# Fetching the weights of a recurrent decoder trunk in pairs of units, 2 MB a transfer, through a ring of eight slots

## The chip, the cores and the metric

The kernel runs on all 8 cores of one Trainium2 chip. Each core has TensorE (PE), VectorE (DVE), ScalarE (ACT), GpSimd (POOL), SyncE (SP) and 16 DMA engines. The metric is the device time in microseconds of the slowest core, as a median over runs.

## The reference

One inference step of one decoder layer, for a prompt of 256 tokens and 8 sample sequences of 4 tokens, which share all weights. All of it is in float32.

```python
h = rmsnorm(x, norm_pre)
p = split_cols(h @ w_in)                 # 2048 -> the inputs, gates, queries of five branches
oa = s5_branch(p["a_x"], ...)            # diagonal complex state space, scan over time, GLU
ob = hgrn2_branch(p["b_q"], p["b_f"], p["b_i"], ...)      # gated linear attention, 8 heads
oc = gla_branch(p["c_q"], p["c_k"], p["c_v"], p["c_r"], ...)
od = rglru_branch(p["d_x"], ...)         # short convolution, block gates, scan over time
oe = mem_attend(p["e_q"], mem_k, mem_v)  # attention into 256 memory tokens
branches = [o * silu(gate) for o, gate in ...]            # each 1024 wide
pb   = [branch @ w_branch[n]]            # 1024 -> 2048, five times
gate = sigmoid(h @ w_merge)              # 2048 -> 5 x 2048
x = x + rmsnorm(sum(gate * pb) @ w_out, norm_post)
```

## The kernel before

Each core owns 32 of the prompt's tokens and one sample sequence, 36 rows. What a recurrence needs from earlier tokens it computes itself, over all 260 tokens. So every core reads all weights once, some 270 MB, from HBM.

The weights are cut into 263 **units** of 1 MB: 128 partitions by 2048 float32, 8 KB a partition. There are two large kinds. An *own* unit is the moving operand of products with the core's own 36 rows (8 matmul records for each unit). A *past* unit is the stationary operand of products with all 260 tokens; ACT and DVE first split it into a high and a low part (w_hi, raw_lo), and PE then makes 48 matmuls of it. The other units belong to the memory attention; three of them (eks, kc, vc) come from tensors of their own.

The order of everything is one list, SCHEDULE, made by the function schedule(): units, and between them the steps of the branches (E attention, A the S5 scan, D the RG-LRU, H the two linear attentions). STREAM is the list of its units. Every engine goes through SCHEDULE in order. PE waits at each unit for its landing and counts the semaphore units_done up behind it. ACT splits a past unit up to AHEAD = 3 units before PE comes to it, so it waits for that landing earlier.

The units go through a ring, the tile raw with SLOTS = 8 slots. SP issues them in order, each into its slot as soon as PE is done with the unit that lay there, and each slot has its own semaphore:

```python
for u, (kind, name, part, parts) in enumerate(STREAM):                    # line 572
    if u >= SLOTS:
        sp.wait_ge(units_done, u - SLOTS + 1)
    sp.dma_start(raw[:, u % SLOTS], ... t["w"][u]).then_inc(landed[u % SLOTS], 16)
```

Other transfers run on queues of their own beside it. SP first loads x. POOL loads parameters, the memory tokens, states, and stores results. ACT stores the new memory keys and values (out_mem_v at line 839, out_mem_k at line 844, 128 KB each, 1 KB a partition). All further work on the tiles that share memory with kv_out and its neighbours waits for both stores on the semaphore kv_stored: ACT at line 862 (the first step of the S5 branch), POOL at line 689, DVE at line 1191.

Units are numbered from 0 here. Unit 91 is the first of the D branch's inputs (dx0), units 92 to 99 are its gate, units 139 to 141 belong to the merge gates of branch C, unit 142 is the first of the GLA keys (ck0), and units 247 to 262 are w_out.

Of the kernel before, what the change touches and what calls it, by code (L numbers as in the profile page):

```python
# [25 lines left out]
P = 128  # L26
# [18 lines left out]
UNIT = 2048  # L45
SLOTS = 8
# [221 lines left out]
KC, VC = ("unit", "kc", "kc", 0, 1), ("unit", "vc", "vc", 0, 1)  # L268
STREAM = [item[1:] for item in SCHEDULE if item[0] == "unit"]
N_UNITS = len(STREAM)  # L270

# [88 lines left out]
def build(nc, t):  # L362
    ctx = ExitStack()
    with ctx:
        def sb(name, shape, stack=ctx, dt=F32):
            return stack.enter_context(nc.sbuf_tensor(name, shape, dt))
# [3 lines left out]
        def S(name):  # L370
            if name not in sems:
                sems[name] = ctx.enter_context(nc.semaphore(name))
            return sems[name]
# [3 lines left out]
        raw = sb("raw", [P, SLOTS, UNIT], x_st)  # L377
# [121 lines left out]

        ps = ctx.enter_context(nc.psum_tensor("ps", [P, 8, 512], F32))  # L500

        landed = [S(f"landed{s}") for s in range(SLOTS)]
        units_done = S("units_done")
        side_done = {b: S(f"side_done{b}") for b in (5, 6, 7)}
        side_free = {b: S(f"side_free{b}") for b in (5, 6, 7)}
# [39 lines left out]
        def wait_turn(eng, name):  # L545

            eng.wait_ge(S("turn_taken"), TURN[name] + 1)
# [8 lines left out]
        def parts_of(u):  # L556

            slot = u % SLOTS
            return [(2 * SPLIT_NO[u] + a, raw[:, slot, cs], raw_lo[:, slot, cs]) for a, cs in enumerate((slice(0, UNIT // 2), slice(UNIT // 2, UNIT)))]
# [7 lines left out]
        @block.sync  # L567
        def _(sp):
            for q in range(4):
                ks = slice(4 * q, 4 * q + 4)  # L570
                sp.dma_start(h[:, ks], t["x"][:, ks]).then_inc(S(f"x_landed{q}"), 16)
            for u, (kind, name, part, parts) in enumerate(STREAM):
                if u >= SLOTS:
                    sp.wait_ge(units_done, u - SLOTS + 1)
                sp.dma_start(raw[:, u % SLOTS], t[kind] if kind in ("eks", "kc", "vc") else t["w"][u]).then_inc(landed[u % SLOTS], 16)
            for p in range(2):
                sp.wait_ge(S("y_ready"), p + 1)
                sp.dma_start(t["out_y"][:, p], y[:, p]).then_inc(S("y_stored"), 16)
            sp.wait_ge(S("y_stored"), 32)
# [148 lines left out]
        def _(act):  # L728
            link = Chain(act, S("act_steps"))

            def f(out, in_, func, sem, **kw):
                act.activation(out, in_, func, **kw).then_inc(S(sem) if isinstance(sem, str) else sem, 1)  # L732
# [228 lines left out]

            def split(u):

                act.wait_ge(landed[u % SLOTS], (u // SLOTS + 1) * 16)
                for n, w, _ in parts_of(u):
                    if n >= 2:
                        act.wait_ge(*(units_done, SPLIT[n // 2 - 1] + 1) if n % 2 else (S("halves_done"), n // 2))
                    f(w_hi[:, n % 2], w, ACT.Copy, "high")
# [10 lines left out]
            for place, item in enumerate(SCHEDULE):  # L979
# [4 lines left out]
                elif item[0] == "unit":  # L984
                    _, kind, name, part, parts = item
# [458 lines left out]
        def _(pe):  # L1444
            def mm(out, a, b, start=True, stop=True):
                return pe.matmul(out, a, b, start=start, stop=stop)  # L1446

            def claim(item):

                for b in banks_of(item):  # L1450
                    if SIDE[item, b]:
                        pe.wait_ge(side_free[b], SIDE[item, b])
# [13 lines left out]
            def own_unit(slot, name, part, parts):  # L1466
                rows, ready = own_rows(name)
                if part == 0:
                    pe.wait_ge(*ready)
                    n = OWN_TURN[name]  # L1470
                    if n >= 2:
                        pe.wait_ge(*taken(OWN_ORDER[n - 2]))
                width = HALF // 2 if name == "cq" else HALF
                n = UNIT // (2 * width)
                w = raw[:, slot].rearrange("p (k j c) -> p k j c", k=n, j=2)
                for k in range(n):
                    kt = part * n + k
                    for j in range(2):
                        ins = mm(own_bank(name)[ROWS * j:ROWS * j + ROWS, 0:width], rows[:, kt], w[:, k, j], kt == 0, kt == parts * n - 1)
                return ins  # L1480

            def past_unit(u, name):

                n = PAST_TURN[name]
                if n == 0:
                    pe.wait_ge(S("h_lo"), 4)
                if n >= 2:
                    pe.wait_ge(S("past_taken"), n - 1)
                out = past_bank(name)[:, 0:T]
                for half, (_, _, w) in enumerate(parts_of(u)):  # L1490
                    high, low = w_hi[:, half].rearrange("p (k c) -> p k c", c=P), w.rearrange("p (k c) -> p k c", c=P)
                    pe.wait_ge(S("low"), 2 * SPLIT_NO[u] + half + 1)
                    for j in range(KT // 2):
                        k = KT // 2 * half + j
                        mm(out, high[:, j], h_hi[:, k], k == 0, False)
                        mm(out, high[:, j], h_lo[:, k], False, False)
                        ins = mm(out, low[:, j], h_hi[:, k], False, k == KT - 1)
                    if half == 0:
                        ins.then_inc(S("halves_done"), 1)
                return ins  # L1500

            def unit(u, item):
                _, kind, name, part, parts = item
                slot = u % SLOTS
                pe.wait_ge(landed[slot], (u // SLOTS + 1) * 16)
                claim(item)
                first = item[:3] + (0,) + item[4:]
                if kind == "own":
                    ins = own_unit(slot, name, part, parts)
                elif kind == "past":  # L1510
                    ins = past_unit(u, name)
                elif kind == "ek":

                    b = banks_of(first)[0]
                    if part == 0:
                        wait_turn(pe, "eq")
                    w = raw[:, slot].rearrange("p (h c) -> p h c", h=HEADS_E)
                    for hd in range(HEADS_E):
                        own = slice(32 * hd, 32 * hd + 32)
                        ins = mm(ps[own, b], q_of["eq"][:, 2 * hd + part, 0:OWN_P], w[:, hd], part == 0, part == 1)  # L1520
                elif kind == "kc":

                    w = raw[:, slot].rearrange("p (k m) -> p k m", m=N_MEM)
                    for d in range(2):
                        for hd in range(HEADS_E):
                            own = slice(32 * hd, 32 * hd + 32)
                            ins = mm(ps[own, 5, N_MEM:2 * N_MEM], q_of["eq"][:, 2 * hd + d, OWN_P:ROWS], w[:, 2 * hd + d], d == 0, d == 1)
                elif kind == "vc":

                    w = raw[:, slot].rearrange("p (m h d) -> p m h d", m=2, d=HD)  # L1530
                    for m in range(2):
                        for hd in range(HEADS_E):
                            own = slice(32 * hd, 32 * hd + 32)
                            ins = mm(ps[own, 5, N_MEM:2 * N_MEM], pT[:, 2 + m, own], w[:, m, hd], m == 0, m == 1)
                elif kind == "ev":

                    if part == 0:
                        wait_freed(pe, ("E", "pmT", 3), 7)
                    w = raw[:, slot].rearrange("p (k h c) -> p k h c", k=2, h=HEADS_E)
                    for k in range(2):  # L1540
                        kt = 2 * part + k
                        for hd in range(HEADS_E):
                            own = slice(32 * hd, 32 * hd + 32)
                            mm(ps[own, 5, 0:HD], pmT[:, kt, own], w[:, k, hd], kt == 0, kt == KT - 1)
                        for hd in range(HEADS_E):
                            own = slice(32 * hd, 32 * hd + 32)
                            ins = mm(ps[own, 6, 0:HD], mT[:, kt, 0:OWN_M], w[:, k, hd], kt == 0, kt == KT - 1)
                else:
                    w = raw[:, slot].rearrange("p (k c) -> p k c", k=KT)
                    for k in range(KT):  # L1550
                        ins = mm(ps[:, 7, 0:N_MEM], w[:, k], mT[:, k], k == 0, k == KT - 1)
                ins.then_inc(units_done, 1)
# [261 lines left out]
def layout(x):  # L1814
# [6 lines left out]
    units = {"glu": moving(g["s5_w_glu"])}  # L1821
# [15 lines left out]
    for name in ("eks", "kc", "vc"):  # L1837
# [5 lines left out]
    states = lambda a: a.reshape(STATES, P, *a.shape[1:]).swapaxes(0, 1)  # L1843
    flat = lambda a: a.reshape(-1, *a.shape[2:])
    shared = {
        "w": np.stack([units[name][part] for _, name, part, _ in STREAM]),
        "norms": np.stack([tiles(g["norm_pre"]), tiles(g["mem_norm"])], 1),
        "const": constants(),
        "cols": np.concatenate([tiles(g["gla_norm"]), tiles(g["hg_norm"]), tiles(g["hg_norm"]), tiles(g["gla_b_up"])], 1),
# [64 lines left out]
```

## Time and profile before

| what | value |
|---|---|
| median of 3 runs | 939.03 us (938.94 to 941.65) |
| the profiled execution | 938.87 us |
| its span, slowest core (core 1) | 937.0 us; the eight cores 931.7 to 937.0 |
| busy, core 1 | PE 811.2 us, DVE 447.4, ACT 256.7, POOL 158.1 |
| DMA, core 1 | 289.20 MB, mean 309 GB/s |
| weight transfers | 263 of 1024 KB, median 12.1 us from issue to landing |

All rows below are of core 1, the slowest, and in microseconds from its span's start unless they say ns. The span is the time from the first to the last instruction; the execution's own time is 1.9 us longer. Busy time of PE counts modelled ends of matmuls, so a busy PE is not one at its peak. The DMA share is the mean busy share of the 16 DMA engines. PEclk is the granted clock of TensorE as a part of full speed.

### The profile page before, as it was taken

How to read it: one execution, taken by the hardware profiler on the slowest of the kernel's cores; microseconds unless marked ns; L12 is line 12 of the kernel's file. 1: busy time of each engine (PE TensorE's matmuls, PEld its weight loads, DVE VectorE, ACT ScalarE, POOL GpSimd, SP SyncE). 2: the span in 40 equal slices, each digit the busy share in tenths (PEclk: the TensorE clock that was granted, in tenths of full speed). 3: DMA queues.
4: the chain of work that ended last, by engine and by line, in shares of the span. 5: the costliest groups of instructions: out<-in, count | busy, mean ns of one | idle time of the engine just before them, and what ended most of it. 6: DMA issues, size and time to landing. Idle time of an engine off the chain costs nothing.

```text
span 937.0 us, 12543 instructions; the slowest of 8 cores (931.7 to 937.0 us)
## 1 busy us (share of the span) xinstructions
PE 811.2 (87%) x5120; PEld 484.1 (52%) x5120; DVE 447.4 (48%) x839; ACT 256.7 (27%) x379; POOL 158.1 (17%) x353
## 2 busy tenths in 40 slices
PE   2779898978867679799998999999999999999875
PEld 1247554843223234267652776775676756774321
DVE  2823214129999999356760325422426542462300
ACT  3512211110010010154651243322217323552000
POOL 3254203704655550000001000000000000000000
PEclk9989999978987779889998999999999999999999
DMA  9999999978987986999999999997899979999996
GB/s 275 330 338 342 338 339 332 329 248 266 324 287 238 325 273 239 327 343 343 323 345 340 341 326 344 298 298 261 289 319 341 343 246 318 314 308 306 303 331 218
DMA packets 41672, 289.20 MB, mean 309 GB/s; under 512 B 4912, under 2 KB 5232, under 8 KB 7568
## 3 DMA queue, kind: packets, MB, share of 16 engines
q1 hardware_dynamic: 38736, 278.45, 89.6%
q0 software_dynamic: 2592, 9.71, 3.2%
q8 instruction: 40, 0.66, 0.3%
q10 hardware_dynamic: 288, 0.26, 0.1%
q14 instruction: 16, 0.13, 0.1%
HBM read 285.41 MB, written 2.98 MB: 308 GB/s over the span
## 4 chain that ended last, share of the span: by engine, by line
PE 58%; DMA 19%; DVE 17%; ACT 3%; issue 2%; SPq 0%; DVEq 0%; ACTq 0%
PE ps L1446 56%; DMA raw<-in_w 18%; DVE a_t L1011 5%; DVE a_t L1026 4%; DVE raw_lo L1017 1%; ACT w_hi L732 1%; DMA out_mem_k<-kv_out 1%; DVE a_t L1014 1%; DVE a_t L1017 1%; DVE a_wb L1023 1%; PE ps L1734 1%; DVE a_h L1014 1%; ACT L732 1%; ACT a_wb L732 0%; DVE a_tab L1023 0%
## 5 line engine op out<-in xcount | busy, mean ns | idle before, releaser
L1446 PE MATMUL ps<-raw,h_own 128*64 128x512 f32 (+1 forms) x1152 | 277.4, 624 | 19.6 <-DMA raw<-in_w 12.8
L1446 PE MATMUL ps<-h_hi,w_hi 128*128 128x260 f32 x704 | 204.8, 291 | 14.1 <-DVE raw_lo L1017 14.0
L1017 DVE TENSOR_TENSOR raw_lo<-raw,w_hi 128x1024 fp32r<-128x1024 f32 x88 | 105.2, 1236 | 205.7 <-ACT w_hi L732 205.6
L1446 PE MATMUL ps<-h_lo,w_hi 128*128 128x260 f32 x704 | 200.7, 285 | 0.0
L1446 PE MATMUL ps<-h_hi,raw_lo 128*128 128x260 f32 x704 | 200.2, 284 | 0.0
L1446 PEld LDWEIGHTS ps<-raw,h_own 128*64 128x64 f32 x1152 | 80.0, 144 | 170.7 <-issue 143.5
L1446 PEld LDWEIGHTS ps<-h_hi,w_hi 128*128 128x128 f32 x704 | 134.3, 191 | 43.2 <-issue 43.0
L1446 PEld LDWEIGHTS ps<-h_hi,raw_lo 128*128 128x128 f32 x704 | 134.4, 191 | 0.0
L1446 PEld LDWEIGHTS ps<-h_lo,w_hi 128*128 128x128 f32 x704 | 134.2, 191 | 0.1
L732 ACT ACTIVATE w_hi<-raw 128x1024 fp32r<-128x1024 f32 x88 | 87.8, 1048 | 46.3 <-DMA raw<-in_w 46.3
L1446 PE MATMUL ps<-raw,shelf 128*64 128x512 f32 x256 | 58.9, 599 | 1.5 <-issue 1.5
L589 POOL TENSOR_TENSOR a_p<-a_tab,st_turn 128x8 f32<-128x8 f32 (+6 forms) x112 | 56.5, 525 | 4.4
L1446 PE MATMUL ps<-raw,late 128*64 128x512 f32 (+1 forms) x176 | 38.7, 581 | 13.2 <-DMA raw<-in_w 12.3
L1026 DVE TENSOR_TENSOR_SCAN a_t<-st_mag,a_t 128x256 f32<-128x256 f32 x64 | 45.6, 773 | 0.6
L589 POOL TENSOR_TENSOR a_tab<-a_p 128x4 f32<-128x4 f32 (+6 forms) x112 | 44.4, 418 | 4.4
L732 ACT ACT_TABLE_LOAD x29 | 37.2, 1283 | 16.6 <-PE ps L1446 11.6
L852 ACT ACTIVATE late<-a_tab,st_turn 128x256 f32<-128x256 f32 x32 | 13.6, 497 | 102.0 <-POOL a_tab L589 102.0
L1011 DVE TENSOR_TENSOR a_t<-ps,a_tab 128x1024 f32<-128x1024 f32 x32 | 37.7, 1219 | 5.0 <-PE ps L1446 4.7
L1446 PE MATMUL ps<-a_us,a_wb 128*128 128x16 f32 x32 | 7.4, 352 | 36.5 <-DVE a_us L1011 35.7
L1446 PEld LDWEIGHTS ps<-raw,shelf 128*64 128x64 f32 x256 | 17.3, 136 | 30.4 <-issue 29.2
L586 POOL DMA_DIRECT2D out_hg_p<-g_v x2 | 1.5, 756 | 181.5 <-DVE g_v L1023 181.5
L1446 PEld LDWEIGHTS ps<-raw,late 128*64 128x64 f32 (+1 forms) x176 | 11.1, 134 | 39.6 <-DMA raw<-in_w 23.8
(289 smaller groups left out, 757.0 us busy)
## 6 DMA issues: line engine op xcount, KB each, us to landing
raw<-in_w SPq DMA_DIRECT2D x260, 1024.0 KB, 12.1
late<-in_x SPq DMA_DIRECT2D x4, 520.0 KB, 7.3
mem<-in_mem POOLq DMA_DIRECT2D x2, 1024.0 KB, 17.7
raw<-in_kc SPq DMA_DIRECT2D x1, 1024.0 KB, 21.0
raw<-in_vc SPq DMA_DIRECT2D x1, 1024.0 KB, 18.3
raw<-in_eks SPq DMA_DIRECT2D x1, 1024.0 KB, 13.9
a_tab<-in_d_w POOLq DMA_DIRECT2D x1, 1024.0 KB, 13.4
gates<-in_a_c POOLq DMA_DIRECT2D x1, 512.0 KB, 10.4
```

Source lines behind the costliest of these rows:

```text
L586: pool.dma_start(dst, src).then_inc(S(name), 16)
L589: return pool.tensor_tensor(out, a, b, op)
L732: act.activation(out, in_, func, **kw).then_inc(S(sem) if isinstance(sem, str) else sem, 1)
L852: ins = act.activation(a_sin[:, :, s], a_tab[:, i % 2, :, s, 0:SEQ // 2], ACT.Copy, scale=st_turn[:, TURNS - 1, 1, 4 * i + s:4 * i + s + 1])
L1011: return dve.tensor_tensor(out, a, b, ALU.mult)
L1014: return dve.tensor_tensor(out, a, b, ALU.add)
L1017: return dve.tensor_tensor(out, a, b, ALU.subtract)
L1023: return dve.scalar_tensor_tensor(out=out, in0=a, scalar=s, in1=b, op0=op0, op1=op1)
L1026: return dve.tensor_tensor_scan(out, a, b, 0.0, ALU.mult, ALU.add)
L1446: return pe.matmul(out, a, b, start=start, stop=stop)
L1734: ins = pe.transpose(ps[0:e - a, b, q * P:(q + 1) * P], past(q, a, e), ident)
```

## The change

Units 2n and 2n + 1 are fetched by one transfer of 2 MB into two neighbouring slots. The weights in HBM are laid out by pairs: for each of the 128 partitions the two units' 8 KB stand side by side, a row of 16 KB. The ring still has 8 slots, now as 4 pairs with 4 semaphores. SP issues a pair when PE is done with both units that lay in its slots. PE and ACT wait for a unit with the count at which its whole pair has landed (LANDED). A pair that contains one of eks, kc and vc is fetched as two transfers of 1 MB on one semaphore, and both must have landed as well; unit 262 is fetched alone.

```diff
+PAIRS = SLOTS // 2
+ALONE = ("eks", "kc", "vc")
+
+
+LANDED = []
+_counts = [0] * PAIRS
+for _n in range(0, N_UNITS, 2):
+    _two = STREAM[_n:_n + 2]
+    _counts[_n // 2 % PAIRS] += 16 * (len(_two) if any(_unit[0] in ALONE for _unit in _two) else 1)
+    LANDED += [_counts[_n // 2 % PAIRS]] * len(_two)
...
-        landed = [S(f"landed{s}") for s in range(SLOTS)]
+        landed = [S(f"landed{n}") for n in range(PAIRS)]
...
-            for u, (kind, name, part, parts) in enumerate(STREAM):
+            for u in range(0, N_UNITS, 2):
+                kinds, slot, got = [unit[0] for unit in STREAM[u:u + 2]], u % SLOTS, landed[u // 2 % PAIRS]
                 if u >= SLOTS:
-                    sp.wait_ge(units_done, u - SLOTS + 1)
-                sp.dma_start(raw[:, u % SLOTS], t[kind] if kind in ("eks", "kc", "vc") else t["w"][u]).then_inc(landed[u % SLOTS], 16)
+                    sp.wait_ge(units_done, u - SLOTS + len(kinds))
+                if any(kind in ALONE for kind in kinds):
+                    for n, kind in enumerate(kinds):
+                        src = t[kind] if kind in ALONE else t["w"][u // 2, :, n * UNIT:(n + 1) * UNIT]
+                        sp.dma_start(raw[:, slot + n], src).then_inc(got, 16)
+                elif len(kinds) == 2:
+                    sp.dma_start(raw[:, slot:slot + 2].rearrange("p n c -> p (n c)"), t["w"][u // 2]).then_inc(got, 16)
+                else:
+                    sp.dma_start(raw[:, slot], t["w"][u // 2, :, 0:UNIT]).then_inc(got, 16)
...
-                act.wait_ge(landed[u % SLOTS], (u // SLOTS + 1) * 16)
+                act.wait_ge(landed[u // 2 % PAIRS], LANDED[u])
...
-                pe.wait_ge(landed[slot], (u // SLOTS + 1) * 16)
+                pe.wait_ge(landed[u // 2 % PAIRS], LANDED[u])
...
-        "w": np.stack([units[name][part] for _, name, part, _ in STREAM]),
+        "w": np.stack([units[name][part] for _, name, part, _ in STREAM + STREAM[:N_UNITS % 2]]).reshape(-1, 2, P, UNIT).swapaxes(1, 2).reshape(-1, P, 2 * UNIT),
```

## Rows read from the trace of the kernel before

**Rows 1.** The page: DMA's busy tenths by slice; queues with packets, MB, share.

```profile
DMA  9999999978987986999999999997899979999996
...
q1 hardware_dynamic: 38736, 278.45, 89.6%
q0 software_dynamic: 2592, 9.71, 3.2%
...
q10 hardware_dynamic: 288, 0.26, 0.1%
```

**Rows 2.** The chain that ended last, in order of time: start, us, what.

```profile
96.46 15.56 DMA raw<-in_w
...
191.39 10.14 DMA out_mem_k<-kv_out
...
491.40 17.62 DMA raw<-in_w
...
885.12 20.44 DMA raw<-in_w
...
929.15 1.96 PE ps L1446 x8
```

**Rows 3.** Stretches: length, busy time and count by engine, PEclk, DMA share, GB/s.

```profile
30.60:112.00 81.40, 68.27 (x448) 44.22 (x448) 28.12 (x35) 24.32 (x35) 35.26 (x69) 0.96 1.00 341
...
191.40:201.60 10.20, 4.88 (x28) 2.00 (x24) 0.65 (x4) 0.00 (x1) 0.00 (x0) 0.84 1.00 330
...
364.40:515.80 151.40, 136.54 (x902) 76.52 (x903) 81.57 (x219) 57.18 (x92) 5.68 (x12) 0.94 0.98 331
515.80:864.50 348.70, 340.10 (x2352) 236.40 (x2346) 141.40 (x208) 125.74 (x166) 4.12 (x6) 1.00 0.94 311
864.50:929.10 64.60, 48.12 (x218) 15.77 (x214) 9.40 (x20) 3.78 (x7) 1.50 (x2) 1.00 0.94 309
```

**Rows 4.** Waits (us in total, times, longest), SP's own, and all landings of raw.

```profile
PEld ps L1446 <- DMA raw<-in_w: 44.8, 22, 4.7
...
SPq L575 <- PE ps L1446: 811.0, 255, 18.8
...
DMA to landing us min/median/max: 4.8/12.1/38.6
```

**Rows 5.** SP's issues counted: from 168.5 to the end, to 358, to 496.

```profile
169.00 738.91 SPq L575 DMA_DIRECT2D raw<-in_w  x215
...
169.00 188.75 SPq L575 DMA_DIRECT2D raw<-in_w  x51
...
169.00 326.16 SPq L575 DMA_DIRECT2D raw<-in_w  x95
```

**Rows 6.** The issue at 364.42 with us to landing; the stretch around it.

```profile
raw<-in_w SPq DMA_DIRECT2D x1, 1024.0 KB, 6.4
...
363.00:367.00 4.00, 4.00 (x26) 2.15 (x26) 3.90 (x8) 0.45 (x2) 0.00 (x0) 1.00 0.21 64
```

**Rows 7.** Single issues with us to landing: at 195.30, at 493.12, at 903.63.

```profile
raw<-in_w SPq DMA_DIRECT2D x1, 1024.0 KB, 11.3
...
raw<-in_w SPq DMA_DIRECT2D x1, 1024.0 KB, 19.4
...
raw<-in_w SPq DMA_DIRECT2D x1, 1024.0 KB, 23.0
```

**Rows 8.** What instructions on raw waited for, 526 to 864: us, times.

```profile
  ACT w_hi L732: 114.9, 26
  issue: 55.8, 199
```

**Rows 9.** Issues on other queues with KB and us to landing.

```profile
late<-in_valid POOLq DMA_DIRECT2D x1, 131.5 KB, 2.5
out_mem_v<-kv_out ACTq DMA_DIRECT2D x1, 128.0 KB, 8.2
```

**Rows 10.** GB/s in 40 slices of 400 to 490 us.

```profile
GB/s 382 346 331 302 353 328 371 350 331 342 350 328 357 353 331 317 342 346 346 360 335 350 328 346 339 350 346 240 284 302 368 328 339 339 368 350 328 320 339 379
```

## The prediction

> **What bounds the kernel now.** I began with the page's slices and queues: the weight queue (q1) takes 89.6% of the DMA engines' time, and they are over 90% busy in most slices [rows 1]. PE is busy 811 of 937 us, by the table above. So two resources are near their limits, and the time depends on which of them ends last in each stretch. The chain of waits in order of time tells that [rows 2]. Up to 112 us it runs through landings of weights, of which the last takes 15.56 us. At 191.39 it passes the store of out_mem_k (10.14 us), behind which the S5 scan stands, a chain on DVE. From 491.40 to 509.02 it is a landing again, then PE's own work, and from 885.12 on landings up to the last weight matmuls at 929.15. The table by stretch shows the same from the other side [rows 3]: DMA share 1.00 up to 112 us, 0.98 from 364.4 to 515.8, then 0.94 with PE busy for 340.1 of 348.7 us.
>
> Inside a stretch the ring decides. PE's weight loads waited for raw weights in 22 places, 44.8 us, and SP waited 255 times for PE to free a slot [rows 4]. A transfer lands 4.8 us after its issue at the least and 12.1 in the median [rows 4], since up to eight lie in the queue. So where the queue is never empty, a landing comes from the stream's rate and not from its own issue; where the ring had been full and the queue empty, the next issue sets everything behind it.
>
> **Part 1: the bytes.** The bytes are the same and so is the HBM traffic. Packets halve: q1 has 38,736 in 0.896 x 16 x 937 us, 347 ns for 7,188 B on average; q0 has 2,592 in 0.032 x 16 x 937 us, 185 ns for 3,746 B [rows 1]. A line through the two gives an estimate of 9 ns per packet beside the bytes. About 16,800 rows and 2,100 semaphore packets fall away, 18,900 x 9 ns / 16 = 10.6 us of engine time over the span. It counts only where landings lead: 81.4 + 151.4 + 64.6 = 297 us of 937 [rows 3], so 3.4 us. Upper bound of the gain 3.4, lower bound 0 (if what slows the packets is HBM and not the engine, time saved is waited). I take -1.5. SP issues half as often, which is worth nothing: SP waited 811.0 us for slots [rows 4].
>
> **Part 2: the coarser ring.** A pair is issued when both old units are done and may be used when both new ones have landed. While the queue holds work, a later issue costs nothing; after the first stretch of landings this covers everything to 364 us. The terms arise where it isn't covered.
>
> (a) *The empty queue at 364 us.* The last 215 issues start at 169.00, so the first of them is unit 48 of 263 (from 0); the 51 issues up to 357.75 us end with unit 98, and 99 follows at 364.42 [rows 5, 6]. Unit 99 landed after 6.4 us, near the least, and the DMA share from 363 to 367 was 0.21: the queue was empty [rows 6]. From there to 515.8 it is 0.98, so the stream that feeds 491 to 509 starts here. With pairs unit 98 waits for unit 91 as 99 does, and both start at 364.4. The stream has one more unit to carry: 1.05 MB at 331 to 341 GB/s, **+3.1 us**. Bounds: 2.5 (at 400 GB/s, above any stretch here) and 3.3.
>
> (b) *The first half waits for the second.* At 491.40 unit 140 is issued and lands at 509.02, where PE has waited for it; unit 141, issued at 493.12, takes 19.4 us, to 512.5 [rows 2, 7]. The count is 95 issues up to 495.16 us, the last of them unit 142 [rows 5]. Units 140 and 141 are a pair, so PE starts 140 at 141's landing: **+3.5 us**. What then stands in order on PE (the rest of 140, a transpose, 141, the low-rank step, the first ck unit) shifts by (a) + (b) = 6.6 us. Bounds 2.5 and 3.5; an own unit is 1.96 us at full clock [rows 2], so nothing of it is hidden by work that PE had ready. Behind it PE is the bound to 864 us and the shift stays.
>
> (c) *From 526 to 864.* Whoever works on raw waited for ACT or for its own sequencer in this stretch and never for a landing [rows 8]. Pairs land up to one unit later (3.1 us) and are issued up to one past unit later (48 matmuls, some 6 us). What hides it is a ring of eight in which DMA is 6% idle; if that cover is gone once or twice, it costs 3 us each. I take 0, upper bound 3.
>
> (d) *The end.* The last unit, 262, is alone; unit 261, issued at 903.63, landed after 23.0 us, at 926.66, and 260 is its pair [rows 7]. PE then has three units of 1.96 us to do: 932.5 instead of 931.1, **+1.4 us**. At 864 us the queue was nearly empty too, but there both parities meet the same issue within 2 us: 0, upper bound 2.
>
> **Part 3: other queues beside 16 KB rows.** out_mem_k is 128 KB on ACT's queue. ACT, POOL and DVE all wait for it at the start of the scan (lines 862, 689, 1191), which is on the chain [rows 2], and the scan is a chain itself, so each microsecond of it reaches 364 us and shifts the ring with it. out_mem_v took 8.2 us, out_mem_k 10.1 us beside a saturated weight queue (share 1.00 from 191.4 to 201.6); the 131.5 KB of in_valid, also rows of about 1 KB, took 2.5 us where weights were few [rows 3, 9]. The extra is 5.7 to 7.6 us. The queue q10 has 288 packets for both stores, 9 per engine each [rows 1]. If each waits for one weight packet (0.39 us with its semaphores left out: 0.896 x 16 x 937 / 34,432), that is 3.5 us; the measured extra is nearer to two. Doubled rows then add 3.5 to 7.6 us, cut where the weights run out: the unit issued at 195.30 landed 11.3 us later, at 206.6, 5.1 us after out_mem_k [rows 7]. Lower bound 0, if the hardware cuts the row in two packets. I take **+4.0 us**. The POOL loads of the start share in this, but the landings up to 112 us come from the sum of bytes: 0.
>
> The Trainium skill, "DMA: Bandwidth & Descriptors", section "Queues, rings and completion order", says that an engine takes turns between queues and drains a whole packet, typically of 9 to 17 descriptors, at each turn. By that rule a store's nine entries would go in one or two turns and doubled weight rows would add an estimated 0.4 to 0.8 us, a sum of 946 us; the extra of 5.7 to 7.6 us in the rows fits more turns than that.
>
> **Sum.** -1.5 + 3.1 + 3.5 + 0 + 1.4 + 4.0 = +10.5 us. The profiled execution took 938.87 us (span 937.0), so 949.4; against the median of 939.03 the same sum gives **949.5 us**. Low ends: -3.4 + 2.5 + 2.5 + 1.4 + 0 = +3.0. High ends: 3.3 + 3.5 + 3 + 1.4 + 2 + 5.1 = +18.3.
>
> **Rivals.** *Faster: 16 KB rows raise the stream's rate.* Its place is the 297 us led by landings, where each percent is 3.0 us. Without the -1.5 my terms are +12.0, so it must exceed 4.0% to break even and 5% to be faster by 0.3% (2.8 us). Slices of the stretch from 400 to 490 range from 240 to 382 GB/s around 339 [rows 10], so 360 (+6%) isn't excluded: -18 + 12 = -6, 933 us. PE's idle time caps it: 13 + 15 + 16 us in the three stretches [rows 3]. Against it: the share is already 1.00 and the 9 ns per packet explain 1%. The Trainium skill, "HBM Reference", section "Specifications (TRN2)", gives each of two cores on one HBM about 358 GB/s; by that page's figure 341 could rise by 5% at most, an estimate of -15 + 12, 936 us. The rows, 331 to 341 in the saturated stretches, lie under it.
>
> *No change to speak of: the small terms meet.* The store keeps its 10 us since its nine packets are found waiting behind other weights than today, the packets save the full 3.4, and (a) and (b) stand at their low ends: +3, 942 us or less. For it speaks only that each end is open by itself.
>
> *The change doesn't do what it says at the engines:* the 16 KB row is carried as two packets of 8 KB. Then part 1 and part 3 vanish and 3.1 + 3.5 + 1.4 = +8 remain: 947 us.
>
> *Slower still: the shorter ring runs empty in 526 to 864.* There a past unit needs its split ready before PE comes, so an even past unit that lands 3.1 us later can stall PE. From two such stalls of 3 us on it decides: 956 us. Against it: no wait at all before [rows 8].
>
> **How the numbers follow.** Chances: forecast 0.52, split rows 0.10, emptier ring 0.08, no change 0.13, faster 0.17. A measurement of this kernel tells about 0.3% from no change, 936.2 to 941.9 us. Slower by more than that: the first three, less 0.02 for the forecast's low end, 0.68; within it 0.15; faster 0.17. The forecast's own range is 942 to 957. The range that leaves 2 in 10 out reaches into the faster rival: **935 to 957**.
>
> **What the changed profile would show.** (a) one issue at about 364 us plus Part 3's shift, after a dip in DMA share, and the landings that end near 509 coming 3 us later than that shift; (b) PE's wait before the first mC1 unit near 513 to 520 longer by 3.5 us; (d) the last three units back to back; Part 3: out_mem_k at 13 to 15 us instead of 10.1. The rate shows in GB/s of the saturated stretches, 331 to 341 before. I am wrong if that rate exceeds 353, if out_mem_k keeps its 10 us, or if PE waits for raw between 526 and 864.

## The result and the profile after

| runs | kernel before | kernel after | ratio, 95% interval |
|---|---|---|---|
| first timing | 938.99 us (935.41 to 941.65) | 957.01 us (953.08 to 958.37) | 1.0181, 1.0148 to 1.0214 |
| again, beside the experiments | 938.61 us | 953.64 us (951.56 to 954.09) | 1.0148, 1.0111 to 1.0186 |

The change costs 14 to 18 us; the forecast was +10.5. Here and below the ratios leave out executions in which one die was granted a clock near 0.8 and that took 5 to 8% longer; the medians of two_of_1mb, issue_by_pairs, mixed_slots and half_slots_2, which hold one or two of them, would be 0.1 to 0.8 us lower without. The profiled execution of after, the shortest of its four, took 953.08 us, 14.2 more than that of before (938.87). Its slowest core is core 4 with 951.1 us; core 1, which all rows of before show, took 950.3. So the rows below are of core 1 again.

The page of the kernel after, its DMA slices and queues (packets, MB, share), which answers [rows 1]:

```profile
DMA  9999998984987986999999998887799979998996
GB/s 279 326 337 331 314 337 278 324 297 182 287 302 266 346 282 229 315 341 340 322 333 331 337 330 300 300 294 278 251 336 334 334 256 319 316 334 277 326 328 221
...
q1 hardware_dynamic: 20304, 278.44, 86.1%
q0 software_dynamic: 2592, 9.71, 3.5%
...
q10 hardware_dynamic: 288, 0.26, 0.1%
```

The packets of the weight queue halved, as the change says: the 16 KB row does go as one packet. The bytes are the same. The slice rates don't rise.

The chain of the kernel after that ended last, core 1 (start, us, what), beside [rows 2]:

```profile
99.02 15.14 DMA raw<-in_w
...
159.97 15.71 DMA raw<-in_w
...
198.25 12.97 DMA out_mem_k<-kv_out
...
355.97 18.47 PE ps L1464 x100
374.46 15.76 DMA raw<-in_w
...
506.95 14.88 DMA raw<-in_w
...
896.47 17.99 DMA raw<-in_w
...
919.86 19.13 DMA raw<-in_w
939.04 5.39 PE ps L1464 x24
```

Read it against [rows 2]. The store of out_mem_k takes 12.97 us instead of 10.14. The landing that ended at 509.02 ends at 506.95 + 14.88 = 521.83, and it is the pair 140 and 141. The last weight work is x24, three units together in 5.39 us, where x8, one unit of 1.96 us, stood alone.

Stretches of the kernel after, core 1: length, busy time and count by engine, PEclk, DMA share, GB/s, beside [rows 3]:

```profile
30.60:112.00 81.40, 68.05 (x432) 43.93 (x430) 29.53 (x37) 24.33 (x35) 37.81 (x72) 0.94 0.99 326
...
371.00:528.00 157.00, 137.21 (x890) 76.62 (x890) 81.90 (x220) 56.84 (x92) 5.68 (x12) 0.95 0.98 329
528.00:877.00 349.00, 340.29 (x2358) 236.68 (x2360) 141.40 (x208) 125.26 (x165) 4.12 (x6) 1.00 0.89 307
877.00:942.00 65.00, 50.24 (x220) 17.08 (x218) 9.40 (x20) 4.33 (x8) 1.50 (x2) 0.95 0.93 316
```

The middle is what it was: 349 us with PE busy for 340.3, where before had 348.7 and 340.1. The stretch ahead of it grew from 151.4 to 157 us, and from 30 to 112 us the rate is 326 GB/s instead of 341 with a share of 0.99. Core 1 is the worst in that; the mean of the eight cores went from 340.1 to 333.9.

What work on raw waited for from 540 to 877, core 1 (us, times), beside [rows 8]:

```profile
  ACT w_hi L750: 114.5, 26
  issue: 55.8, 199
```

No landing is among them. On the other seven cores there are at most 1.4 us of such waits in three places (core 2), so the shorter ring doesn't run empty there.

Forty slices from 355 to 400 us of the kernel after, and from 348 to 393 of the kernel before (both 1.1 us a slice, core 1):

```profile
DMA  9920000969992019899998989999699898899999
GB/s 408 408 117 15 0 0 0 233 262 437 393 451 87 0 29 262 364 364 350 379 306 277 313 269 306 342 248 350 218 328 306 313 393 277 339 346 306 346 339 371
```

```profile
DMA  9998900048999600489999989989999999999999
GB/s 371 328 277 320 408 36 0 0 58 364 408 408 335 269 36 0 87 313 400 444 291 335 255 240 306 328 255 291 328 364 342 342 335 357 335 353 320 331 375 284
```

Both have two holes and then a full queue. In before, the second hole ends with unit 99; in after it ends at 370.9 us with the pair 98 and 99, and there is one unit more to carry behind it.

**The delay by stage.** PE counts every unit done, so the traces give, unit by unit, how much later than in the profile before. The table has the mean of the eight cores, in us, split at six units: 49 is the last ahead of out_mem_k's store, 50 the first behind it, 91 ends the scan, 144 is the second GLA key, 240 lies near 870 us, 262 is the last. The other kernels are those of the next section.

| kernel | to 49 | store, 49 to 50 | scan, 50 to 91 | 91 to 144 | 144 to 240 | end, 240 to 262 | sum |
|---|---|---|---|---|---|---|---|
| after | -0.3 | +4.7 | -0.7 | +6.3 | +0.4 | +3.8 | +14.2 |
| after_again | -0.3 | +4.6 | -1.8 | +6.3 | +0.8 | +3.6 | +13.1 |
| two_of_1mb | -2.9 | +1.9 | -0.4 | +5.2 | +0.6 | +3.3 | +7.7 |
| rows_of_8kb | -1.3 | +2.4 | -0.7 | +5.4 | +0.2 | +3.1 | +9.0 |
| shifted_pairs | +1.5 | +5.0 | +0.4 | +4.3 | +0.4 | +2.4 | +13.8 |
| landing_by_pairs | -1.5 | +1.6 | -1.3 | +4.0 | +0.9 | +1.6 | +5.3 |
| issue_by_pairs | +1.5 | +1.9 | -0.6 | +1.9 | +1.7 | +2.1 | +8.3 |
| rows_of_4kb | +1.6 | +0.4 | -0.3 | +2.7 | +1.4 | +1.0 | +6.9 |
| half_slots | +2.5 | -1.1 | +0.9 | +0.7 | +0.4 | -1.3 | +2.2 |
| mixed_slots | -1.9 | +0.3 | -0.1 | -2.8 | +0.8 | -0.8 | -4.5 |

One profile is one execution: the first column moves by up to 4 us among kernels that are alike there. A second profile of half_slots had -1.6 to unit 49 where the first had +2.5, and agreed within 1.2 us in the stages behind the store. Behind unit 91 single cores lie some 1 to 2 us about these means (standard deviation), ahead of it up to 5, and all rows share the one profile of before; so differences under 1 us say nothing. Sums are therefore read from timed rounds, stages from here.

### The profile page after: what moved, and what is told of

It is laid out like the page before. It is cut to its first block, busy times and chain, and to the rows that moved or that the text cites. A ratio compares the mean times of both kernels' runs of the same rounds, so it can differ in the third digit from the quotient of the medians.

```text
span 950.3 us, 12415 instructions; the slowest of 8 cores (945.2 to 951.1 us)
## 1 busy us (share of the span) xinstructions
PE 828.6 (87%) x5120; PEld 489.5 (52%) x5120; DVE 447.1 (47%) x839; ACT 256.7 (27%) x379; POOL 160.2 (17%) x353
## 3 DMA queue, kind: packets, MB, share of 16 engines
q1 hardware_dynamic: 20304, 278.44, 86.1%
## 4 chain that ended last, share of the span: by engine, by line
PE 58%; DMA 21%; DVE 14%; ACT 3%; issue 2%; SPq 0%; DVEq 0%; ACTq 0%
PE ps L1464 56%; DMA raw<-in_w 20%; DVE a_t L1029 4%; DVE a_t L1044 4%; ACT w_hi L750 1%; DVE raw_lo L1035 1%; DMA out_mem_k<-kv_out 1%; DVE a_t L1032 1%; DVE a_t L1035 1%; PE ps L1752 1%; DVE a_h L1032 1%; DVE a_tab L1041 1%; DVE a_wb L1041 0%; ACT L750 0%; ACT a_wb L750 0%
## 5 line engine op out<-in xcount | busy, mean ns | idle before, releaser
L1464 PE MATMUL ps<-raw,h_own 128*64 128x512 f32 (+1 forms) x1152 | 290.0, 649 | 21.5 <-DMA raw<-in_w 21.5
L1464 PEld LDWEIGHTS ps<-raw,h_own 128*64 128x64 f32 x1152 | 82.8, 149 | 180.1 <-issue 147.2
L750 ACT ACTIVATE g_v<-ps 128x260 f32<-128x260 f32 (+1 forms) x20 | 8.6, 430 | 83.5 <-PE ps L1464 83.5
```

## The experiments

Two theories stood at the start. RING: the coarser issue and landing cost most of it, at 364 to 526 us and at the end; the 16 KB rows cost a few us at the store. ROWS: the 16 KB rows cost it, by a slower stream or a slower store. The first four kernels ran on one chip beside a kernel before of 938.61 us, the next four beside 940.91 us, the last two beside 938.2 us.

**after_again.** The kernel after, unchanged, as the mark for the others.

> The changed kernel once more, beside the next three. Both theories: 957 us as before, 18 over the kernel before; a span of 951 to 956.

953.64 us, ratio 1.0148 (1.0111 to 1.0186). The 957 that was expected is missed by 3.4 us, with overlapping intervals of the two ratios. The next three are read against this 953.64.

**two_of_1mb.** The ring of pairs stays; each pair is fetched as two transfers of 1 MB on its semaphore, rows of 8 KB.

```diff
-    _counts[_n // 2 % PAIRS] += 16 * (len(_two) if any(_unit[0] in ALONE for _unit in _two) else 1)
+    _counts[_n // 2 % PAIRS] += 16 * len(_two)
...
+                for n, kind in enumerate(kinds):
+                    sp.dma_start(raw[:, slot + n], t[kind] if kind in ALONE else t["w"][u + n]).then_inc(got, 16)
```

> The ring of pairs as changed (issue when both old units are done, use when both new ones have landed), but each pair is fetched as two transfers of 1 MB with rows of 8 KB. Theory RING: the coarser ring costs most of the time (the empty queue at 364 us and the first unit that waits for the second, 6 us; 3 us at the ax7 unit before 191 us; 1.4 us at the end), and 16 KB rows cost the rest through the store out_mem_k (4 us over the cores): 950 us, 3 to 5 under the changed kernel beyond what a slower stream adds, and out_mem_k back at 6 to 10 us. Rival ROWS: the 16 KB rows themselves make the loss (the stream ran at 333 instead of 341 GB/s from 30 to 113 us, stores and loads of other queues wait behind them): 941 us, no more than 3 over the kernel before.

950.09 us, ratio 1.0106 (1.0069 to 1.0144). That is RING's number, 9 us above ROWS'.

**rows_of_8kb.** One transfer of 2 MB for a pair, but of 256 rows of 8 KB.

```diff
-                    sp.dma_start(raw[:, slot:slot + 2].rearrange("p n c -> p (n c)"), t["w"][u // 2]).then_inc(got, 16)
+                    sp.dma_start(raw[:, slot:slot + 2], t["w"][u // 2].rearrange("n p c -> p n c")).then_inc(got, 16)
...
-... .reshape(-1, 2, P, UNIT).swapaxes(1, 2).reshape(-1, P, 2 * UNIT),
+... .reshape(-1, 2, P, UNIT),
```

> As changed, one transfer of 2 MB for a pair, but the two units lie one behind the other in HBM, so that a row is 8 KB again (256 rows a transfer). Theory RING: within 2 us of the kernel with two transfers of 1 MB, 950 us. Rival ROWS: 941 us. If neither: if it is like the changed kernel, 957, the size of the transfer and not of the row costs.

949.84 us, ratio 1.0114 (1.0080 to 1.0147). Level with two_of_1mb: the size of the transfer costs nothing by itself. The ring alone costs some 11 us, the rows the remaining 4 or so (3.6 and 3.8 by these medians); all runs that the two ratios use, 947.7 to 951.0 us, lie under the shortest of after_again, 951.6. Where the rows tell is the store; the chains of two_of_1mb and of rows_of_8kb, core 1, have at that place

```profile
190.64 9.19 DMA out_mem_k<-kv_out
```

```profile
195.59 8.89 DMA out_mem_k<-kv_out
```

against 12.97 us in after. As a mean over the cores it is 9.1 and 9.3 us in these two, 11.9 in both profiles of after.

**shifted_pairs.** The kernel after with the pairs moved by one unit: unit 0 alone, then 1 and 2, 3 and 4, and so on, so that unit 99 pairs with 100, 140 with 139, 262 with 261.

```diff
-            for u in range(0, N_UNITS, 2):
+            sp.dma_start(raw[:, 1], t["w"][0, :, UNIT:2 * UNIT]).then_inc(landed[0], 16)
+            for u in range(1, N_UNITS, 2):
...
-                    sp.wait_ge(units_done, u - SLOTS + len(kinds))
+                    sp.wait_ge(units_done, u - SLOTS + 2)
```

> As changed, with 16 KB rows, but the pairs are shifted by one: unit 0 alone, then 1 and 2, 3 and 4, up to 261 and 262. Theory RING: what a pair costs hangs on which two units it binds. Unit 98 is issued with 97 after unit 90, so the queue at 364 us gets one unit less to carry in its full stretch but starts 2 us later; ck1 (unit 144) is the second of its pair and waits for none behind it; ax7 (44) likewise: 951 to 953 us, 4 to 6 under the changed kernel. Rival ROWS: 957 us, as the changed kernel.

955.6 us, ratio 1.0174 (1.0136 to 1.0211), not faster than after. RING's 951 to 953 is missed, and the 957 of ROWS, which the two kernels above had refuted, came nearer: the shift simply gained nothing. In the table two stages do gain, 2.0 us from 91 to 144 and 1.4 at the end, but not the 3 to 6 that was expected, and the start loses 1.8 in this one profile. Another unit now has to wait for its partner: with every pairing some unit in the stretch of landings is the first of its pair. Here it is unit 141, which waits for 142; the chain, core 1, has the landing of these two:

```profile
505.32 17.65 DMA raw<-in_w
```

The argument from even and odd unit numbers was too sharp.

**landing_by_pairs and issue_by_pairs.** The kernel before with one half of the coarser ring each. In the first, PE and ACT wait for both units of a pair, but each is issued by itself; in the second, both are issued once both old units are done, but each is waited for by itself.

```diff
-                pe.wait_ge(landed[slot], (u // SLOTS + 1) * 16)
+                for n in range(u & ~1, min((u | 1) + 1, N_UNITS)):
+                    pe.wait_ge(landed[n % SLOTS], (n // SLOTS + 1) * 16)
```

```diff
-                    sp.wait_ge(units_done, u - SLOTS + 1)
+                    sp.wait_ge(units_done, min(u | 1, N_UNITS - 1) - SLOTS + 1)
```

> The kernel before, with one thing of the change: PE and ACT wait until both units of a pair have landed; every unit is still issued by itself, in rows of 8 KB, as soon as its own slot is free. What is to be told apart is which half of the coarser ring costs the 11 us that the ring alone showed (950 us in two transfers of 1 MB). Theory BOTH (landing and issue each have their place): unit 140 or the split of the first ck unit waits for the second landing, +3 between 364 and 526 us, and unit 260 waits for 261, +1.5 at the end: 943.5 us, 1.005. Rival LANDING (the first half waits for the second everywhere that counts, a later issue is hidden by the queue): all of it, 949 to 950 us. Rival ISSUE: 939 us.

> The kernel before, with the other half alone: both units of a pair are issued when the old units in both their slots are done; each is waited for by itself, rows of 8 KB. Theory BOTH: one unit more to carry from the empty queue at 364 us on, +3 by 526 us, and the same again where the queue runs empty at 864 us, +2 at the end: 944 us, 1.006. Rival LANDING: 939 us, since the queue hides the later issue. Rival ISSUE: 949 to 950 us.

947.3 us, ratio 1.0056 (1.0033 to 1.0078), and 947.66 us, ratio 1.0061 (1.0031 to 1.0090). Each costs a little over half a per cent, by the ratios 5.3 and 5.7 us, give or take 2 to 3; the two together make the 11 of the ring. BOTH holds, and neither half hides behind the other as far as these intervals tell. The profile of issue_by_pairs is the second longest of its runs, 953.92 us, so its sum in the table, +8.3, is too high. The table parts them by stage: from 91 to 144 the landing costs 4.0 and the issue 1.9; at the end 1.6 and 2.1. The chain of landing_by_pairs, core 1, ends with the three units at once:

```profile
909.20 18.95 DMA raw<-in_w
928.29 7.08 PE ps L1447 x24
```

That of issue_by_pairs, core 4, ends with one unit alone, whose landing is later instead:

```profile
499.67 15.96 DMA raw<-in_w
...
914.30 21.71 DMA raw<-in_w
936.06 1.96 PE ps L1446 x8
```

**rows_of_4kb.** The kernel before, each 1 MB transfer laid out as 256 rows of 4 KB; nothing else changes (the three units from tensors of their own keep rows of 8 KB).

```diff
+                    sp.dma_start(raw[:, u % SLOTS].rearrange("p (n c) -> p n c", n=2), t["w"][u].rearrange("n p c -> p n c")).then_inc(landed[u % SLOTS], 16)
...
-        "w": np.stack([units[name][part] for _, name, part, _ in STREAM]),
+        "w": np.stack([units[name][part] for _, name, part, _ in STREAM]).reshape(-1, P, 2, UNIT // 2).swapaxes(1, 2),
```

> The kernel before with each 1 MB transfer laid out as 256 rows of 4 KB (two for each partition); ring, issue and landing as before. Theory ROWS COST THE OTHER QUEUES (a store's packet waits behind one row of weights, and the stream keeps its rate): out_mem_k, 8.0 us as a mean over the cores with rows of 8 KB and 11.9 with 16 KB, falls to about 6, and the scan and all behind it starts 2 us earlier: 937 us, 0.998. Rival PACKETS (9 ns for each packet beside its bytes): 33,700 more rows x 9 ns / 16 = 19 us of engine time, of which the 297 of 937 us count in which landings lead: +6, less the store's 2, so 943 us, 1.004, and a rate in the saturated stretches under 335 GB/s instead of 341.

946.17 us, ratio 1.0048 (1.0030 to 1.0065): slower, by PACKETS. The store does get shorter (7.5 us as a mean over the cores), and the stream loses more than that. Its weight queue and its stretch from 30 to 112 us, core 1, columns as above:

```profile
q1 hardware_dynamic: 72016, 278.45, 89.9%
```

```profile
30.60:112.00 81.40, 68.19 (x426) 45.34 (x424) 30.39 (x39) 25.09 (x36) 35.17 (x69) 0.92 0.99 331
```

331 GB/s, on every core 327 to 333, against 339 to 341 in before.

**half_slots.** The opposite of the change: 16 half slots, each unit fetched as two transfers of 512 KB in rows of 4 KB; units_done counts halves, and PE and ACT wait for each half when they come to it.

```diff
+                for n in range(2):
+                    cs = slice(n * UNIT // 2, (n + 1) * UNIT // 2)
+                    if u >= SLOTS:
+                        sp.wait_ge(units_done, 2 * (u - SLOTS) + n + 1)
+                    sp.dma_start(raw[:, u % SLOTS, cs], ... t["w"][2 * u + n]).then_inc(landed[2 * (u % SLOTS) + n], 16)
```

> The opposite of the change: a ring of 16 half slots, each unit fetched as two transfers of 512 KB in rows of 4 KB, each half issued when PE is done with the half that lay there and waited for by itself (kc alone waits for both). Theory RING (the price goes with the size of what is issued and waited for): half a unit less to carry from 364 us on (-1.5), units and splits start at their first half's landing (-1.5), the last unit starts half a unit earlier (-1), the store beside 4 KB rows (-2): 933 us, 0.994. Rival PACKETS: 33,700 more rows cost 6 us where landings lead, which takes all of it back: 939 us. Rival NO GAIN BELOW 1 MB (the ring already lands early enough, only the store gains): 937 us, the same as the 4 KB rows alone.

940.03 us, ratio 0.9981 (0.9963 to 0.9999), and in a second set, beside the next kernel:

> The kernel with half slots everywhere again, on the same chip as the mixed one, to compare the two: 0.998 of the kernel before, 937 to 939 us, by both theories; RING AND ROWS has it 4 us behind the mixed one, the rival level with it.

937.09 us, ratio 0.9986 (0.9971 to 1.0001). Both intervals leave out RING's 0.994, and the 1.000 of PACKETS lies at the edge of both; the ratios lie nearest to the 0.998 of NO GAIN. But NO GAIN's reason, that the finer ring gives nothing and the kernel is level with the 4 KB rows alone, is refuted: against rows_of_4kb the finer ring gives back 6 us (946.17 to 940.03). So RING and PACKETS are both in it: what the finer ring gains over the kernel before, the smaller rows take again for the most part. From 30 to 112 us this kernel too runs at 330 GB/s on core 1:

```profile
30.60:112.00 81.40, 69.94 (x458) 43.68 (x454) 33.56 (x42) 26.29 (x37) 36.19 (x69) 0.95 1.00 330
```

**mixed_slots.** So the halves are used only where the ring has a price, for 41 of 263 units; all others stay at 1 MB in rows of 8 KB.

```diff
+HALVED = {*range(49, 59), *range(97, 101), *range(138, 148), *range(246, N_UNITS)}
...
+                for n in range(2 if u in HALVED else 1):
...
+                        sp.wait_ge(units_done, 2 * (u - SLOTS) + (n + 1 if u in HALVED else 2))
```

> The kernel before with half slots (two transfers of 512 KB in rows of 4 KB, issued and waited for half by half) only for the units where the traces showed a price of the ring: 49 to 58 (queued beside out_mem_k), 97 to 100 (the empty queue at 364 us), 138 to 147 (the landings near 509 us) and 246 to 262 (the end), 41 of 263; all others are 1 MB in rows of 8 KB. Theory RING AND ROWS (the price of the ring sits in these places and the price of 4 KB rows in the two saturated stretches, which now stay at 8 KB): store -1, 364 to 526 us -2, end -3: 933 us, 0.994, and 340 GB/s from 30 to 112 us instead of the 331 of the half slots everywhere. Rival NOTHING TO GET (the half slots' gain at one place is made up by a later start of the landings elsewhere): 939 us, like the half slots everywhere.

933.63 us, ratio 0.9948 (0.9930 to 0.9967): the number of RING AND ROWS, and faster than the kernel before and than half slots everywhere. By stage it came out otherwise than expected: 2.8 us less from 91 to 144 where 2 were expected, but only 0.8 at the end instead of 3, and nothing at the store against the short stores of before; the 1.9 up to unit 49 are within what that column moves by. Its stretch from 30 to 112 us is at 341 GB/s again, and its chain, core 1, passes the store in 6.70 us and a landing that ends at 486.43 + 16.97 = 503.40 instead of 509.02:

```profile
30.60:112.00 81.40, 69.47 (x442) 45.16 (x442) 33.90 (x40) 26.28 (x37) 35.76 (x69) 0.91 1.00 341
```

```profile
190.62 6.70 DMA out_mem_k<-kv_out
...
486.43 16.97 DMA raw<-in_w
...
905.42 18.17 DMA raw<-in_w
```

## Why the prediction was right or wrong, point by point

The direction was right, and so were the places but for two: the bytes gave nothing back, and the end has a second price, that of the later issue, which the working put at nothing. The sum was too small: +10.5 against 14 to 18, so that the time lies at the upper edge of the range, 957. By its own steps:

**Part 1, the bytes: -1.5 forecast; no gain came.** The 9 ns per packet were read from two queues' averages and turned into a faster stream at 16 KB. It isn't faster in any profile: from 30 to 112 us 333.9 and 332.4 GB/s in the two of after and 339 in shifted_pairs, as means over the cores, against 338.5 to 341.3 in the five kernels with rows of 8 KB throughout. Unit 49, behind this stretch, ends 0.3 us earlier than before, within what that column moves by. Bytes of the weight queue over the time that its packets were on the engines tell the rest: 339.5, 341.0 and 342.8 GB/s in these three with rows of 16 KB, 339.2 to 342.7 with 8 KB, 331.2 to 332.0 with 4 KB. So a row of 16 KB is level with one of 8 KB, and after's lower rate comes for a good part from idle engines (share 0.98 or 0.99 on five of its eight cores, 0.97 to 0.99 on seven in after_again; 1.00 on five in shifted_pairs). Downwards the same 9 ns did hold: 386 ns for an 8 KB row at 340 GB/s, so 198 instead of 193 for 4 KB, 2.3% by estimate and 2.6% measured. What failed was carrying the line past the sizes that it came from, and a loss had been left out of the bounds.

**(a) and (b), 364 to 526 us: +6.6 forecast, 6.3 measured** in both profiles of after, 5.2 and 5.4 with the ring alone. Each part was shown by itself: (b), forecast 3.5, is the 4.0 of landing_by_pairs; (a), forecast 3.1, is the 1.9 of issue_by_pairs. On core 1 it happened as written: unit 91 ends 6.4 us later than before, and the pair 140 and 141 lands 12.8 us later than 140 did, so 6.4 more. On core 4 the wait sits one step further on, at the split of unit 144, whose pair lands at 537.8.

**(c), 526 to 864 us: 0 forecast, +0.4 and +0.8 measured,** with hardly a landing among the waits. The rival of an emptier ring is out.

**(d), the end: +1.4 forecast, 3.8 and 3.6 measured. This is the term that was mis-sized most.** Its own mechanism, unit 260 waiting for 261, has its size: 1.6 in landing_by_pairs. But the step also said that at 864 us "both parities meet the same issue within 2 us: 0, upper bound 2", and issue_by_pairs, which has only that, shows 2.1. The queue runs empty there too: units 244 and 246 of issue_by_pairs, issued between 861 and 879 us, land after 5.4 to 6.8 us on the four cores read for it (0, 1, 4 and 5), near the least of 4.8. So what (a) says of 364 us holds again. The upper bound was the right value.

**Part 3, the store: +4.0 forecast; out_mem_k went from 8.0 to 11.9 us** as a mean over the cores, and unit 50 from unit 49 by 4.7 and 4.6. But the profile of before had a short store on two cores (5.5 and 6.2 us). The four other kernels whose rows are 8 KB throughout have 8.7 to 9.3, and 1.6 to 2.4 in that column. So the rows themselves cost 2.9 us, and the other 1.0 of the 3.9 belongs to the one profile of before; that 4.0 and 3.9 agree is in part luck.

The working, nine entries that each wait for one row of weights, is borne out by the sizes: 7.5 us beside rows of 4 KB, 9.0 beside 8 KB, 11.9 beside 16 KB, 0.37 us for each KB of row (half_slots, with rows of 4 KB in a finer ring, has 6.5 and 7.0). Nine rows of 8 KB more at 386 ns would be 3.5, and 2.9 is four fifths of that. What it does not bear out is that the whole extra of 5.7 to 7.6 us is such waiting, nearly two rows for each entry. In every kernel the store's first row starts 3.5 to 4.3 us after the issue, whatever the weight rows. What goes with them is mainly the time from its first row to its last: 3.1 us beside 4 KB (2.4 and 2.5 in half_slots), 4.0 to 4.9 beside 8 KB (3.4 in before, with its two short stores), 6.6 to 6.9 beside 16 KB, all as means over the cores.

The Trainium skill, "DMA: Bandwidth & Descriptors", section "Queues, rings and completion order", has a queue drained by a whole packet of several descriptors at a turn. The prediction's estimate of 0.4 to 0.8 us counted one row of weights a turn; with 9 to 17 rows a turn for the weight queue as well, one turn would be an estimate by that page of 3.5 to 6.6 us (at 0.39 us a row), so the size alone doesn't decide against it. The packet records do. In unbroken runs each packet starts 3 or 4 ns before the recorded end of the one ahead of it. By that mark the store's 1,024 rows on the eight cores are followed in after by a packet of the weight queue in 849 cases and by another row of the store in 119 (33 fit both, 23 neither); in landing_by_pairs, with rows of 8 KB, by the weight queue in 943 and by the store alone in none (80 and 1). So the two queues take turns row by row here, not by several rows at a time; the store doesn't agree with the page's packet, and the measurement decides.

**Sum of the measured terms,** as means of the cores of one execution: -0.3 + 4.7 - 0.7 + 6.3 + 0.4 + 3.8 = 14.2. Against the forecast's +10.5 that is 2.4 more at the end, 0.7 at the store, and 1.5 of bytes that didn't come, 4.6 in all; the other columns make -0.9 of it. Why the first timing gave 18.0 and the second 15.0 wasn't looked into; their intervals overlap.

**The rivals.** A faster stream: excluded by every rate, none of them above 343 GB/s on any core from 30 to 112 us. Rows split in two packets: excluded, since q1 has 20,304 packets and the store grew. Small terms that meet: excluded, since the store grew and (a) and (b) came to 6.3 where their low ends were 5.0.

**A larger transfer.** The Trainium skill, "DMA: Bandwidth & Descriptors", section "Rules for kernel authors", asks for 1 MiB or more for the best bandwidth. The runs agree that 1 MB is enough, and show nothing above it: 2 MB in rows of 8 KB took the same time as 1 MB (949.84 and 950.09 us). And 512 KB was not worse for being smaller but for its 4 KB rows: half_slots ran at 331 GB/s, as rows_of_4kb did with 1 MB. Transfers of 512 KB in rows of 8 KB were not run.

## What to carry to other kernels

A transfer's size in a ring is paid wherever the queue has run empty or a landing leads, once for the later issue and once for the first half that waits for the second; in the long stretch where the consumer is the bound it cost 0.2 to 0.9 us (1.7 in the long profile of issue_by_pairs). So look for the places first, and use small transfers there. The small ones of these runs cost something where the stream leads, by their shorter rows: 41 halved units of 263 gave 0.5%, halves everywhere 0.1 to 0.2%. A small store on another queue, if a chain hangs on it, pays for the row size of the big stream.

## What the runs showed of the hardware that was not expected

- The stream from HBM ran at 331 GB/s with rows of 4 KB, 338 to 341 at 8 KB, 332 to 339 at 16 KB (30 to 112 us, means over 8 cores). Over the time that weight packets were on the engines, 16 KB and 8 KB are level (339.5 to 342.8 and 339.2 to 342.7), and 4 KB is 2 to 3% slower. Why the engines were idle for more of the time in after was not settled.
- In both profiles of after the cores drift apart in that stretch: 326 to 343 and 327 to 340 GB/s among the eight, 339 to 341 in before. The rows alone don't do it: shifted_pairs, with the same rows of 16 KB, has 336 to 342.
- A store of 128 KB with rows of 1 KB took 7.5, 9.0 and 11.9 us beside weight rows of 4, 8 and 16 KB on another queue, almost a straight line. Its first row starts about 4 us after the issue in all of them; from then on the two queues take turns row by row.
